# Sparse attention of a prompt and of sample tokens, from two stages one after the other to one stream of items

**Profile.** One profiled execution on the slowest core, in us unless ns is written; L12 is line 12 of the kernel. 1 busy time (PEld: TensorE's weight loads), 2 busy tenths in 40 slices (PEclk: granted clock), 3 DMA queues, 4 the chain that ended last, 5 costly groups with the idle time before them and its releaser, 6 DMA issues. The chain is left out here.

```text
span 3044.8 us, 53568 instructions
## 1 busy us (share of the span) xinstructions
PE 2761.1 (91%) x22092; PEld 2495.9 (82%) x22092; DVE 1334.6 (44%) x2374; ACT 861.7 (28%) x1595; POOL 683.9 (22%) x531
## 2 busy tenths in 40 slices
PE   8999999999799869996679999778899999999996
PEld 7999999999578645553268999755799999999995
DVE  5999987031343466653133532130332423323234
ACT  4332112122233347771222221140222122120222
POOL 1222212111343200002415242000141212122223
PEclk9999999999888889995689999997799999999998
DMA  5112252322666330007835422214111111111111
GB/s 172 54 52 85 93 104 86 99 78 78 209 207 194 98 124 31 31 1 248 262 121 174 169 85 71 73 65 196 42 49 42 46 45 49 42 49 42 49 42 64
DMA packets 149205, 290.89 MB, mean 96 GB/s; under 512 B 29211, under 2 KB 93659, under 8 KB 146565
## 3 DMA queue, kind: packets, MB, share of 16 engines
q1 hardware_dynamic: 137302, 256.04, 26.2%
q0 software_dynamic: 11520, 31.47, 3.4%
q10 hardware_dynamic: 144, 0.00, 0.0%
HBM read 246.50 MB, written 51.93 MB: 98 GB/s over the span
## 5 line engine op out<-in xcount | busy, mean ns | idle before, releaser
L158 POOL TENSOR_TENSOR mlp_w_low<-mlp_w_raw,mlp_w_high 128x1024 fp32r<-128x1024 f32 x72 | 173.7, 2413 | 857.1 <-ACT mlp_w_high L154 857.1
L342 PE MATMUL in_psum<-x_high,in_w_high 128*128 128x352 f32 x1416 | 266.9, 330 | 23.9 <-DVE x_low L537 13.9
L158 POOL TENSOR_TENSOR in_w_low<-in_w_raw,in_w_high 128x1024 fp32r<-128x1024 f32 x59 | 145.1, 2460 | 574.7 <-ACT in_w_high L154 574.7
L2730 PE MATMUL mlp_psum<-mlp_in,mlp_w_high 128*128 128x352 f32 x1536 | 264.9, 324 | 0.0
L342 PEld LDWEIGHTS in_psum<-x_high,in_w_high 128*128 128x128 f32 x1416 | 236.8, 191 | 32.4 <-issue 17.1
L342 PE MATMUL in_psum<-x_low,in_w_high 128*128 128x352 f32 x1416 | 259.4, 325 | 0.0
L342 PE MATMUL in_psum<-x_high,in_w_low 128*128 128x352 f32 x1416 | 258.5, 324 | 0.0
L154 ACT ACTIVATE mlp_w_high<-mlp_w_raw 128x1024 fp32r<-128x1024 f32 x72 | 76.4, 1061 | 621.8 <-PE mlp_psum L2730 617.5
L2730 PEld LDWEIGHTS mlp_psum<-mlp_in,mlp_w_high 128*128 128x128 f32 x1536 | 251.2, 189 | 0.2
L342 PEld LDWEIGHTS in_psum<-x_low,in_w_high 128*128 128x128 f32 x1416 | 235.4, 190 | 0.0
L342 PEld LDWEIGHTS in_psum<-x_high,in_w_low 128*128 128x128 f32 x1416 | 234.2, 189 | 0.0
(11 more groups left out here) (462 smaller groups left out, 4620.2 us busy)
## 6 DMA issues: line engine op xcount, KB each, us to landing
mlp_w_raw<-in_w_mlp SPq DMA_DIRECT2D x64, 512.0 KB, 3.5
in_w_raw<-in_w_in SPq DMA_DIRECT2D x59, 512.0 KB, 4.3
ss_ring<-in_cache_slc SPq DMA_DIRECT2D x144, 128.0 KB, 4.0
u_scratch<-stage SPq DMA_DIRECT2D x32, 528.0 KB, 5.3
gdnp_page_ring<-in_cache_cmp POOLq DMA_DIRECT2D x128, 128.0 KB, 4.0
gdnp_page_ring<-in_cache_cmp SPq DMA_DIRECT2D x128, 128.0 KB, 3.8
ss_ring<-in_cache_slc POOLq DMA_DIRECT2D x112, 128.0 KB, 4.2
aux<-u_scratch SPq DMA_DIRECT2D x24, 528.0 KB, 3.8
```

Source lines behind the costliest of these rows:

```text
L158: self.nc.gpsimd.tensor_tensor(self.low[:, i % 2, 0:k * P], self.raw[:, i % 2, 0:k * P], self.high[:, i % 2, 0:k * P].bitcast(F32), ALU.su ...
L342: return mm(psum[:, e % 2, n, 0:WN], w[:, i % 2, c * P:(c + 1) * P], a[:, c, n * WN:(n + 1) * WN], start=x == 0 and c == 0, stop=x == 2 an ...
L2730: return mm(psum[:, e % 2, n, 0:WN], w[:, i % 2, c * P:(c + 1) * P], a(c)[:, column(n)], start=x == 0 and c == 0, stop=x == 2 and c == CHU ...
```

**Timings so far.**

| | us |
|---|---|
| median of three executions | 3046.87 |
| span of the profiled execution | 3044.8 |
| PE (TensorE) busy | 2761.1 (91%) |
| PEld (weight load) busy | 2495.9 (82%) |
| DVE (VectorE) busy | 1334.6 (44%) |
| ACT (ScalarE) busy | 861.7 (28%) |
| POOL (GpSimd) busy | 683.9 (22%) |

**Task.**

```python
def nsa_cmp_slc(q, q_pos, kc, vc, c_end, ksb, vsb, rel_bias):
    s_c = einsum(q, kc) * scale + head_bias(rel_bias, rel_c)       # compressed blocks of 32 keys
    p_c = masked_softmax(s_c, rel_c >= 0)
    o_c = einsum(p_c, vc)
    imp = p_c.sum(heads of the group), added up per block of 64 keys
    score = where(valid, imp + where(forced, 1e4, 0), -1)
    _, idx = lax.top_k(score, min(16, nsb))                       # the best 16 blocks
    ks, vs = gather(ksb, idx), gather(vsb, idx)
    o_s = softmax(einsum(q, ks) * scale + bias_s, rel_s >= 0) @ vs
# window part: the same softmax over the last 512 keys
# prompt: 1024 keys are 16 blocks, so every block is selected
# sample: 4096 past keys per sequence, in pages of 128 found through page_table
```

**Modification.**

`sparse_prompt` and `sparse_sample` become one stage, `sparse`. Its head does the samples' biases, compressed attention, ranking and block mask together with the prompt's value transposes and compressed keys. Then one list of 50 items runs through the same pipeline (scores of item i beside the tail of item i-3): the 32 prompt items, and between them 18 sets of the samples (16 page sets and 2 windows, now in the same page layout), from the fourth prompt item on, two sets for three prompt items. The ring has two places. It lies in the SBUF that two of the three branch results held: the convolution's result goes to DRAM in the delta rule stage, the delta rule's result at the start of `sparse`, and both are read back at the start of the mixing stage, which now takes the attention's tiles first. The `kv_prompt` tensor shares the first ring place, so set 0 waits until it has been read; set 1 waits for the spilled result; every later set waits for the last value product of the set two before it.

```diff
-    SQ, RN = branches[:, 1, 0:2, :], branches[:, 1, 2:4, :]
+    SQ, RN = branches[:, 0, 0:2, :], branches[:, 0, 2:4, :]
     Y = branches[:, 2, :, :]
-    conv = branches[:, 0, :, :]
+    conv = branches[:, 1, :, :]
 
...
+            sp.dma_start(spill, conv).then_inc(sent, 16)
...
-def sparse_prompt(nc, t, u, kv, toeplitz, ident, by_token, out):
...
-def sparse_sample(nc, t, u, kv, pages, kct, vc, rb, ident, by_token, out):
...
+def sparse(nc, t, u, kv, toeplitz, ident, by_token, out, gdn, spill, space, pages, kct, vc_past, past_space, rb):
...
+    HB, SETS, FIRST_SET = NB // 2, 2, 3
...
+    SLOTS, TBANKS, REGIONS, LAG = 4, 3, 4, 3
+    PROMPT, SET = range(2)
+    PAGES, NEWKEYS = "pages", "new"
+    sets = [(x, hf, c) for hf in range(2) for x, c in [(WIN, 0)] + [(SLC, c) for c in range(NCH)]]
+    NS = len(sets)
+    has_new = lambda j: sets[j][0] == WIN or sets[j][2] == NCH - 1
+    stat_of = lambda j: 2 + j
+    items = []
+    for n in range(GQ * NT):
+        items.append((PROMPT, n // NT, n % NT))
+        items += [(SET, j, 0) for j in range(NS) if FIRST_SET + j * 3 // 2 == n]
+    NI = len(items)
...
+        place[0] = space
+        ring = alias("ring", [P, SETS, HB, 4, 2 * PAGE])
+        place[0] = space
+        kvp = alias("kv_prompt", [P, 4, TP])
+        place[0] = past_space
...
+        def place_free(eng, j):
+            if j >= SETS:
+                eng.wait_ge(o_mm, item_of_set[j - SETS] + 1)
+            elif j == 0:
+                eng.wait_ge(v_turned, 1)
+                eng.wait_ge(cmp_ready, 1)
+            else:
+                eng.wait_ge(spilled, 16)
...
         def load_set(eng, j, places, landed):
-            at = NB * N_PAGES + j * len(PLACES) + PLACES.index(places[0])
+            x, hf, c = sets[j]
+            if x == WIN:
+                place_free(eng, j)
+                src = t["cache_win_pages"][hf * HB:(hf + 1) * HB].rearrange("b k p n -> p (b k) n")
+                eng.dma_start(ring[:, j % SETS, :, :, :].rearrange("p b k n -> p (b k) n"), src).then_inc(landed[j % SETS], 16)
+                return
+            at = NB * N_PAGES + (hf * NCH + c) * len(PLACES) + PLACES.index(places[0])
             numbers = page_numbers(nc, eng.engine, pages, at, len(places))
-            if j >= SETS:
-                eng.wait_ge(pv_mm, unit_of[(SLC,) + divmod(j - SETS, NCH)] + 1)
+            place_free(eng, j)
             for (b, k), n in zip(places, numbers):
                 eng.dma_start(ring[:, j % SETS, b, k, :], t["cache_slc"][bass.DynSlice(n, 1), :, :].rearrange("a p n -> (a p) n")
                               ).then_inc(landed[j % SETS], 16)
 
         @block.sync
         def _(sp):
...
+            sp.dma_start(kvp[:, 0:2, :], kv[0:2, :, 0:TP].rearrange("k p n -> p k n")).then_inc(cmp_in, 16)
+            for i, kind in enumerate((KV_VSLC, KV_VWIN)):
+                sp.dma_start(kvp[:, 2 + i, :], kv[kind, :, 0:TP]).then_inc(v_in, 16)
+            for i, kind in enumerate((KV_KSLC, KV_KWIN)):
+                sp.dma_start(kk[:, i, :], kv[kind, :, 0:TP]).then_inc(k_in, 16)
+            load(0)
+            sp.dma_start(spill, gdn).then_inc(spilled, 16)
+            load(1)
+            wanted = [(item_of_set[j - SETS] if j >= SETS else -1, 0, j) for j in range(NS)]
+            wanted += [(last_of_head[r - 2], 1, r) for r in range(2, GQ)]
+            for _, which, n in sorted(wanted):
+                if which:
+                    load(n)
+                else:
+                    load_set(sp, n, FOR_SP, set_in)
+            sp.wait_ge(spilled, 16)
...
+            def score(i, c):
+                kind, n, tt = items[i]
+                G = first_chunk[i] + c
+                if G >= 2:
+                    pe.wait_ge(biased, G - 1)
+                if kind == SET:
+                    pe.wait_ge(set_in[n % SETS], sp_loads(n))
+                    if pool_loads(n):
+                        pe.wait_ge(set_in_pool[n % SETS], pool_loads(n))
+                    for b in range(HB):
+                        last = mm(score_bank(G, 0)[strip(b), :], queries(sets[n][1], b), ring[:, n % SETS, b, :, 0:PAGE],
+                                  start=True, stop=True)
...
+            def turn(i, k):
+                kind, n, tt = items[i]
+                G = first_group[i] + k
+                if k == 0:
+                    pe.wait_ge(*((probs_ready, prompts_before[i + 1]) if kind == PROMPT else (exp_ready, i + 1)))
+                if G >= TBANKS:
+                    pe.wait_ge(pt_out, G - TBANKS + 1)
+                group = groups(i)[k]
+                if group == PAGES:
+                    for j in range(4):
+                        last = tr(turn_bank(G)[:, j * P:(j + 1) * P], s_[:, i % SLOTS, 0, j * P:(j + 1) * P], ident[:, :])
...
+            pe.wait_ge(v_ready, 1)
+            pe.wait_ge(k_in, 32)
+            for i in range(NI + LAG):
+                if i == LAG:
+                    pe.wait_ge(vc_ready, 1)
+                    pe.wait_ge(masks_ready, 1)
+                scoring = [(i, c) for c in range(n_chunks(i))] if i < NI else []
+                tailing = [(i - LAG, s) for s in range(len(groups(i - LAG)) + 1)] if i >= LAG else []
+                for which, (n, k) in merged(scoring, tailing):
+                    (tail if which else score)(n, k)
...
+            for i in range(NI + 1):
+                if i < NI:
+                    biases(i)
+                if i >= 1:
+                    scales(i - 1)
+                for hf in range(2):
+                    if i == last_set[hf]:
+                        largest(hf)
+                    if i == last_set[hf] + 2:
+                        coefficients(hf)
+                    if i == min(last_set[hf] + LAG + 2, NI):
+                        weigh(hf)
 
 
...
+            for i in range(2):
+                sp.dma_start(branches[:, 1 + i, :, :], spill[i]).then_inc(branch_in, 16)
...
+                if n >= 4:
+                    act.wait_ge(branch_in, 32)
...
-                           (rows, toeplitz), pages, kct, vc)
-                sparse_prompt(nc, t, u, kv, toeplitz, ident, by_token, branches[:, 2])
-                sparse_sample(nc, t, u, kv, pages, kct, vc, rb, ident, by_token, branches[:, 2])
+                delta_rule(nc, t, u, qkvs, by_token, ones, ident, norm_g[:, 0:1], branches[:, 2], o["gdn_p"], o["gdn_s"],
+                           (rows, toeplitz), pages, kct, vc, branches[:, 1], spill[0])
+                sparse(nc, t, u, kv, toeplitz, ident, by_token, branches[:, 0], branches[:, 2], spill[1], at + 4 * 4 * W, pages, kct, vc,
...
-    arrays["w_branch"] = np.concatenate([weight_tiles(x) for x in (a["w_pa"][0], a["w_pb"][0], w_pc)], 0)
+    arrays["w_branch"] = np.concatenate([weight_tiles(x) for x in (w_pc, a["w_pa"][0], a["w_pb"][0])], 0)
```

More of the change, by code:

```diff
@@ L1716, in sparse_sample @@
     NBIAS = C_FAR + 1
[L1717 to L1730 removed]
+    CMP, SLC, WIN = range(3)
@@ new lines, in sparse, with spans @@
+    NI = len(items)
+    item_of_set = {j: i for i, (kind, j, _) in enumerate(items) if kind == SET}
+    prompts_before = [sum(kind == PROMPT for kind, _, _ in items[:i]) for i in range(NI + 1)]
+    last_of_head = {r: i for i, (kind, r, _) in enumerate(items) if kind == PROMPT}
+    last_set = {hf: item_of_set[hf * (NCH + 1) + NCH] for hf in range(2)}
+    def spans(tt):
+        nk, nw, ncmp = P * (tt + 1), P * min(tt + 1, 5), 4 * (tt + 1)
+        return (SLC, 0, nk), (WIN, nk, nw), (CMP, nk + nw, ncmp)
@@ new lines, in chunks, with groups @@
+    def chunks(tt):
+        found = {}
+        for x, at, n in spans(tt):
+            c, part = at, 0
+            while c < at + n:
+                w = min(at + n, (c // BANK + 1) * BANK) - c
+                found.setdefault(c // BANK, []).append((x, c, w, c - at, part))
+                c, part = c + w, part + 1
+        return [found[k] for k in sorted(found)]
+    def groups(i):
+        kind, n, tt = items[i]
+        if kind == SET:
+            return [PAGES] + [NEWKEYS] * has_new(n)
+        (_, s0, _), (_, w0, _), (_, c0, nc_) = spans(tt)
+        blocks = [(SLC, s0 + b * P, b) for b in range(tt + 1)]
+        blocks += [(WIN, w0 + j * P, max(0, tt - 4) + j) for j in range(min(tt + 1, 5))]
+        return [blocks[i:i + 2] for i in range(0, len(blocks), 2)] + [[(CMP, c0, 0)]]
@@ L1840, in values @@
-            def values(i):
-                x, hf, c = units[i]
-                pe.wait_ge(pt_ready, i + 1)
-                if i >= 2:
-                    pe.wait_ge(o_ready, i - 1)
-                n = 1 if x == CMP else 4
-                for k in range(n):
-                    for b in range(HB):
-                        if x == CMP:
-                            v = vc[:, hf * HB + b, :]
-                        elif x == WIN:
-                            v = vwin[:, b, k, :]
-                        else:
-                            v = ring[:, (hf * NCH + c) % SETS, b, k, PAGE:2 * PAGE]
```

(216 more changed lines are left out.)

606 lines of the change are left out of this document (148 added, 458 removed).

**Forecast.** Prompt stage bound by TensorE at full clock, sample stage by page loads and short waits. Merged stage: 382 us without stalls plus 38 us of stalls, 420 us, 58 us less; hence 2990 us, 8 times in 10 between 2965 and 3022 us.

**Effect.** Faster: a run takes 1.2% less time than it did.

The kernel takes 3014.7 us (median; 3008.45 to 3017.73) against 3049.55 us for the kernel before on the same chip, a ratio of 0.9883 with a 95% interval of 0.9862 to 0.9905: 35 us or 1.2% faster. The forecast was 2990 us, with a range of 2965 to 3022 us; the saving is 35 us where 58 us were forecast for the stage. The profiled execution takes 3012.9 us, 32 us less than the profiled one before.

The account below looks back on a forecast made before the run.

Parts of the forecast that it names:

- a head of 45 us: Start of the new stage: about 45 us, mostly the ranking, with the prompt's own head hidden in it.
- prompt items of 280 us: Prompt items in the new stage: 280 us, bound by TensorE at full clock and moving almost nothing.
- 47 us of products of the sets: Samples' products in the new stage: 43 us for the sets' matmuls at full clock and 4 us for the windows.
- an end of 10 us: End of the new stage: 10 us for the last products, weighting and barrier.
- the clock should stay up: New stage: sample products in the prompt stream, with loads under the prompt's matmuls, should keep TensorE's clock up.
- stalls as a matter of late pages: New stage: 38 us of stalls, as short prompt items will not cover a set's load; copies waited for included.
- Spilling and reading back: Spilling and reading back 6.5 MB lies beside other work and costs 0 to 5 us.
- the forecast's slow case: All 16 later loads exposed, 160 us instead of 38, prompt matmuls losing some clock: about 3120 us; no separate chance given.
- the ring's two places and the short items: With a ring of two, loads start three items late; short prompt items will not cover load of 7 plus 3 us.

**Why the prediction was right in direction and too large in size.**

**The cause of the gain.** The samples' page sets were moved out of a stage of their own, in which they took 128 us at a clock of 0.62 with transfers at 231 GB/s, in between the prompt's items, where they add 108 us (388 us of stream against 280 us of prompt items). The two stage heads, 20 and 40 us, became one of 50 us. That is 20 + 10 = 30 us of the 35 us measured. With the sets left out of the new stage the kernel takes 2905.77 us, 109 us less than 3014.7 us, and its prompt items take 281 us, so the 108 us are the sets'. The 10 us of the heads are read from the two traces; no run isolates them. That the sets became cheaper because their loads run beside the prompt's matmuls is argued: leaving the loads out of the new kernel shortens it by 23 us only (2992.2 us), so most of their time is hidden, but the change also rewrote the work of a set, and no run has the new sets behind the prompt with their loads.

**Why no more was gained.** The new stage was forecast as 420 us: a head of 45 us, prompt items of 280 us, 47 us of products of the sets, 38 us in which TensorE stands still for the sets, and an end of 10 us. It takes 449 us. The 29 us too many are the head (5 us), the end (1 us), 1 us of products, 3 us more of standing still, and 19 us for which the forecast had no term: the low clock. They are read so. TensorE is busy for 327.3 us of the stream. With the sets behind the prompt's items and no page loads after the first two sets, the same number of products within 5 takes 260.8 + 47.7 = 308.5 us, at a clock of 0.99 and 1.00; that is 19 us less. And TensorE stands still for 60.7 us of the stream against 19.9 us in the old prompt items, 41 us more.

Seen by cause, the sets could have cost 53 us, which is what they take in that run, and cost 108 us, 55 us more. With page loads left out after the first two sets and the order kept the stream is 368 us instead of 388 us, so waiting for pages, and the low clock behind such waits, costs 20 us. The rest, about 35 us in the profiles, is the interleaving itself: with no loads, sets between prompt items make a kernel of 2992.2 us and sets behind them one of 2965.59 us, 27 us less by the medians and 20 us less by the ratios to the kernel before.

**The step that failed: "the clock should stay up", and stalls as a matter of late pages.** The forecast put the cost of a fallen clock at nothing, since products of sets between products of the prompt should keep it up. The prompt items had run at a clock of 0.99; the new stream has 0.92, and that is the 19 us. The 38 us of standing still, reckoned mainly from late page sets, came out near the measured 41 us, but in part by luck: pages account for only 17.3 us, in four waits. Beside them TensorE waited 34.1 us for ScalarE's copies and 8.5 us for VectorE, where the prompt items alone had 15.1 us and 1.4 us before. These waits are not all new, as the samples' stage before had 25.3 us of waits for copies of its own; they were carried into the new stream.

A set is a short item, one bias pass for VectorE, one exponential and one or two copies for ScalarE, between prompt items with up to six exponentials and eight copies. While TensorE works on the tail of an item, ScalarE begins with an exponential of the item two places later, whose maxima VectorE has often not finished, and the copy that TensorE needs stands behind it. In the trace TensorE stood still for 1.86 us in this way before its value products at 1223.27 us. With the first copy put ahead of that exponential, and nothing else changed, the kernel takes 2991.04 us, 18 us less by the ratios and 24 us by the medians. TensorE's waits for copies fall from 34.1 to 9.7 us, its busy time from 327.3 to 316.6 us and the clock rises from 0.92 to 0.95. So the order in ScalarE's queue is shown as a cause of this loss, of the waits and of the low clock. How much of the interleaving's 20 to 27 us it is stays open, since some of the gain is likely the prompt items' own, which wait 15.0 us for copies even without sets.

The page "PSUM — Partial Sum Buffer" of the Trainium skill, section "Engine vs sequencer instructions", says that the queues of ScalarE and VectorE are strictly first in, first out. The trace agrees: the copy that those products waited for starts, at 1222.55 us, only when the exponential at 1221.94 us and the read of its accumulator are done, though its transposes had run since 1220.32 us.

**The low clock.** It falls in the stream also where no page is waited for: to 0.66 from 1150 to 1155 us after a wait of 1.55 us for a copy, and with page loads left out to 0.51 from 1325 to 1330 us, behind a pause for VectorE. The page "TensorE: Matmul & The Clock Gate" of the Trainium skill, section "A second HAM failure mode: psum-queue depth-cycling", describes a bf16 kernel whose clock swings because TensorE idles briefly and often between groups of matmuls. This trace agrees in that the clock swings, with a mean of 0.92 against 0.99 for the unmixed prompt items, between many short waits: 42.6 us of them for copies and maxima, in 40 waits. Not all of the swing lies there: the two longest waits for pages, 4.2 and 7.8 us, are each followed by products at half clock too. And the length of the last wait does not decide alone: after a wait of 2.02 us for a copy, up to 1262.2 us, the clock stayed at 1.00.

**What held.** Prompt items: 280 us forecast, 281 us with the sets left out. Products of the sets: 47 us forecast (43 us for page sets and 4 us for windows, the 4 us without a row behind them), 47.7 us measured at full clock. Head: 45 us forecast, 50 us measured. End of the stage: 10 and 11 us. Spilling and reading back: 0 to 5 us forecast, nothing visible, although the forecast's 6.5 MB were too few (the bytes moved went from 290.89 to 299.54 MB, 8.65 MB); the work behind the stage takes 1490 us against 1493 us. The page waits: four of them, the longest 7.8 us, not all sixteen later loads exposed, which was the forecast's slow case with 3120 us. Delaying the bias tables of later heads by some sets leaves the time the same within the intervals (3011.03 us) and 11.4 of 17.3 us of page waits. So the place of the tables is not the greater part of them. That the ring's two places and the short items are, as forecast, is not shown; a deeper ring was not tried.

**What to carry to other kernels.**

When a second kind of item is put into a running pipeline, do not price it by its own work alone, but ask also what waits behind what on each in-order engine: the sets needed 53 us and cost 108 us, and less than half of the excess was the loads that one thinks of first. Give the clock a term in the sum: it cost 19 us here. In a step that serves two items, let an engine do first what the bottleneck engine waits for next, and what itself waits for others later; one line moved was worth 18 us by the ratios. But don't take the waits of an engine that is not the bottleneck for time that can be won: scaling an item later took away 20 of VectorE's 26 us of waiting for exponentials and cost 52 us, because the scaled probabilities then reached TensorE too late.

**What was not expected of the hardware.**

- Small matmuls of page sets alone, without loads, kept TensorE at a clock of 1.00 (47.66 us busy in 53 us), whereas in the old samples' stage, with 26.1 us of waits for pages and 25.3 us for copies, the same kind of products had 0.62 (74.32 us busy in 128 us).
- The clock fell to between 0.5 and 0.8 in stretches of five microseconds although TensorE had waited for no page there: from 1150 to 1155 us it was busy 4.05 of 5 us, with a wait of 1.55 us for a copy up to 1150.95 us, and the clock was 0.66.
- From 1520 to 1530 us, at the start of mixing, 4.3 MB of branch results are read back beside the stage's own loads; together they moved at 423 GB/s, and the work behind the stage takes 1490 us against 1493 us before.
